# Stick-breaking remainders from a high and a low part of L, with a feature half in front of them

**Profiler page.** The page is one execution under the profiler, slowest core; times in us unless marked ns, Lnnn a source line. Parts: engine busy times, 40 slices in busy tenths (PEclk is TensorE's granted clock), DMA queues, the critical chain, the costliest instruction groups (busy, mean ns, idle before and its releaser), DMA issues.

```text
span 1618.7 us, 30649 instructions
## 1 busy us (share of the span) xinstructions
PE 1556.1 (96%) x11772; PEld 1415.8 (87%) x11772; DVE 883.4 (55%) x1534; ACT 683.5 (42%) x995; POOL 276.4 (17%) x474
## 2 busy tenths in 40 slices
PE   6999989999999999999999998899999999999998
PEld 5787746999999999999977776479999999999998
DVE  6668884245555553222857688624455555432345
ACT  4444556244444442224443444644444444322241
POOL 3420340111111110100115105202111111101000
PEclk8999999999999999999999999999999999999999
DMA  5233144123333233322222511332233323333221
GB/s 166 66 99 87 34 142 110 53 66 91 91 90 89 80 87 100 92 81 85 79 69 77 138 40 58 105 98 86 72 91 91 91 78 91 98 88 92 84 70 61
DMA packets 225719, 140.24 MB, mean 87 GB/s; under 512 B 13122, under 2 KB 219604, under 8 KB 225552
## 3 DMA queue, kind: packets, MB, share of 16 engines
q1 hardware_dynamic: 223220, 133.46, 28.3%
q0 software_dynamic: 2400, 5.42, 1.0%
HBM read 131.21 MB, written 7.65 MB: 86 GB/s over the span
## 4 chain that ended last, share of the span: by engine, by line
PE 79%; DVE 13%; ACT 3%; issue 3%; POOL 1%; DMA 0%; DVEq 0%; SPq 0%; ACTq 0%; POOLq 0%
PE ps L1714 23%; PE ps L1716 22%; PE ps L1715 22%; DVE score L1379 3%; DVE m L1376 3%; DVE w_L L1270 2%; PE ps L2065 1%; PE ps L1994 1%; DVE Lb L1451 1%; PE ps L1741 1%; PE ps L1797 1%; PE ps L1905 1%; PE ps L1767 1%; PE ps L2149 1%; PE ps L1907 1%
## 5 line engine op out<-in xcount | busy, mean ns | idle before, releaser
L1714 PE MATMUL ps<-bH,w_H 128*128 128x272 f32 x1664 | 481.1, 289 | 4.7 <-DVE w_L L1270 3.2
L1270 DVE TENSOR_TENSOR w_L<-w_raw,w_H 128x1024 fp32r<-128x1024 f32 (+4 forms) x236 | 257.6, 1100 | 414.1 <-ACT w_H L890 411.3
L1716 PE MATMUL ps<-bH,w_L 128*128 128x272 f32 x1664 | 479.6, 288 | 0.0
L1715 PE MATMUL ps<-bL,w_H 128*128 128x272 f32 x1664 | 477.9, 287 | 0.0
L890 ACT ACTIVATE w_H<-w_raw 128x1024 fp32r<-128x1024 f32 (+4 forms) x236 | 220.1, 943 | 270.1 <-PE ps L1716 269.4
L1714 PEld LDWEIGHTS ps<-bH,w_H 128*128 128x128 f32 x1664 | 312.6, 188 | 6.3 <-DVE w_L L1270 4.1
L1715 PEld LDWEIGHTS ps<-bL,w_H 128*128 128x128 f32 x1664 | 313.6, 188 | 0.1
L1716 PEld LDWEIGHTS ps<-bH,w_L 128*128 128x128 f32 x1664 | 312.6, 188 | 0.0
L1714 PE MATMUL ps<-actH,w_H 128*128 128x272 f32 x704 | 204.2, 290 | 0.0
L1716 PE MATMUL ps<-actH,w_L 128*128 128x272 f32 x704 | 203.8, 289 | 0.0
L1715 PE MATMUL ps<-actL,w_H 128*128 128x272 f32 x704 | 202.7, 288 | 0.0
(11 more groups left out here) (343 smaller groups left out, 2326.6 us busy)
## 6 DMA issues: line engine op xcount, KB each, us to landing
w_raw<-in_w_up SPq DMA_DIRECT2D x88, 512.0 KB, 3.7
w_raw<-in_w_down SPq DMA_DIRECT2D x32, 512.0 KB, 3.9
w_raw<-in_w_in SPq DMA_DIRECT2D x24, 512.0 KB, 5.0
w_raw<-in_w_ple_gate SPq DMA_DIRECT2D x16, 512.0 KB, 3.9
w_raw<-in_w_down SPq DMA_DIRECT2D x16, 384.0 KB, 3.4
w_raw<-in_w_out SPq DMA_DIRECT2D x16, 320.0 KB, 3.5
w_raw<-in_w_in SPq DMA_DIRECT2D x8, 452.0 KB, 4.0
w_raw<-in_w_in SPq DMA_DIRECT2D x8, 384.0 KB, 3.6
```

Source lines behind the costliest of these rows:

```text
L1270: ins = dve.tensor_tensor(w_L[u % SPLIT][:, a:b], w_raw[raw_slot(l, u)][:, a:b], w_H[u % SPLIT][:, a:b].bitcast(F32), ALU.subtract)
L1714: pe.matmul(out, wh, xh, start=start, stop=False)
L1715: pe.matmul(out, wh, xl, start=False, stop=False)
L1716: return pe.matmul(out, wl, xh, start=False, stop=stop)
```

**Old kernel.**

- median of the runs: 1617.29 us
- profiled execution: 1620.47 us, span 1618.7 us
- TensorE busy: 1556.1 us, 96% of the span
- VectorE busy: 883.4 us, 55%
- ScalarE busy: 683.5 us, 42%
- chain that ended last, by engine: PE 79%, DVE 13%, ACT 3%, issue 3%

**Task.**

```python
def stick_breaking_block(q_pos, q, k, v, k_pos):
    z = jnp.einsum('bqhd,bshd->bhqs', q, k).astype(jnp.float32) * q.shape[-1] ** -0.5
    strict = (k_pos[None, :] < q_pos[:, None])[None, None]
    log_rem = jnp.where(strict, jax.nn.log_sigmoid(-z), 0.0)
    rev = lax.cumsum(log_rem, axis=3, reverse=True)
    log_a = jnp.where(strict, z + rev, -jnp.inf)
    a = jnp.exp(log_a).astype(v.dtype)
    return jnp.einsum('bhqs,bshd->bqhd', a, v)
```

**Modification.** After the clamp ScalarE copies L into an fp32r tile `L_high`, and VectorE subtracts that from L into `L_low`. The remainders are made from both, with fp32r casts of the triangle and of the block of -1, which VectorE makes once in each layer. On TensorE the first half of the feature block `2q + 4` goes in front of the remainders, and the second half is cut in two around the product with V. On VectorE the eviction of the feature block goes between the two clamps of a pair, and the two subtractions behind them. On ScalarE the two copies go ahead of the next weight split.

```diff
+                def stick_high(h):
+
+                    act.wait_ge(b_dve, at(b_dve, 4 * (h // 2) + h % 2 + 1))
                     if h >= 2:
                         act.wait_ge(b_o, at(b_o, h - 1))
+                    copy(L_high[:, h % 2, :], Lb[:, h % 2, :]).then_inc(b_act, 1)
...
                     r1 = stick_exp(e1)
                     stick_ln(e0, r0)
                     stick_ln(e1, r1)
-                    split(U_F + 2 * q + 5)
...
+                    stick_high(e0)
+                    stick_high(e1)
+                    split(U_F + 2 * q + 5)
...
+                for i, m in enumerate((ntri, nones)):
+                    ins = dve.tensor_copy(con_r[:, P * i:P * i + P], m)
...
+                def stick_low(h):
+
+                    dve.wait_ge(b_act, at(b_act, 4 * (h // 2) + h % 2 + 3))
+                    lo(L_low[:, h % 2, :], Lb[:, h % 2, :], L_high[:, h % 2, :]).then_inc(b_dve, 1)
...
                 select(1, 6, 11)
                 stick_max(0)
+                feature_out(3)
                 stick_max(1)
-                feature_out(3)
+                stick_low(0)
+                stick_low(1)
                 split(17)
...
                 def remainders(h):
 
-                    pe.wait_ge(b_max, at(b_max, h + 1))
-                    for i in range(4):
-                        mm = pe.matmul(bz(h, i), ntri, b_blk(Lb, h, i), start=False, stop=i == 3, skip_group_check=True)
-                        for j in range(i + 1, 4):
-                            pe.matmul(bz(h, i, P * (j - i)), nones, b_blk(Lb, h, j), start=False, stop=j == 3, skip_group_check=True)
+                    pe.wait_ge(b_dve, at(b_dve, 4 * (h // 2) + h % 2 + 3))
+                    for part in (L_high, L_low):
+                        for i in range(4):
+                            mm = pe.matmul(bz(h, i), ntri_r, b_blk(part, h, i), start=False, stop=False, skip_group_check=True)
+                    for part in (L_high, L_low):
+                        for i in range(3):
+                            for j in range(i + 1, 4):
+                                mm = pe.matmul(bz(h, i, P * (j - i)), nones_r, b_blk(part, h, j), start=False,
+                                               stop=part is L_low and j == 3, skip_group_check=True)
                     mm.then_inc(b_tri, 1)
...
                     feature(2 * q + 3, 0)
                     feature(2 * q + 3, 1)
+                    if q < 2:
+                        feature(2 * q + 4, 0)
                     remainders(2 * q)
                     if q < 2:
                         remainders(2 * q + 1)
-                        feature(2 * q + 4, 0)
+                        feature(2 * q + 4, 1, 0, 4)
                         b_out(q)
-                        feature(2 * q + 4, 1)
+                        feature(2 * q + 4, 1, 4, KD)
```

More of the change, by code:

```diff
@@ L217, in build @@
         stick.close()
+        stick = ExitStack()
+        L_low = sb("L_low", [P, 2, LW], F32R, stick)
+        L_high = sb("L_high", [P, 2, LW], F32R, stick)
+        stick.close()
+        stick = ExitStack()
+        sb("stick_skip", [P, 9896], F32, stick)
+        con_r = sb("con_r", [P, 2 * P], F32R, stick)
+        stick.close()
         soft = ExitStack()
@@ L327, in build @@
         pooled_ok, y_mm, y_hi, y_lo = sg("pooled_ok", 2), sg("y_mm", 2), sg("y_hi", 2), sg("y_lo", 2)
-        b_z, b_ln, b_max = sg("b_z", 6), sg("b_ln", 6), sg("b_max", 6)
+        b_z, b_act, b_dve = sg("b_z", 6), sg("b_act", 12), sg("b_dve", 12)
         b_tri, b_exp, b_o, b_cp, b_hi, b_lo = sg("b_tri", 6), sg("b_exp", 6), sg("b_o", 6), sg("b_cp", 2), sg("b_hi", 3), sg("b_lo", 3)
@@ L361, in build @@
         ident = con[:, C_ID:C_ID + P]
+        ntri_r, nones_r = con_r[:, 0:P], con_r[:, P:2 * P]
         ntri, nones, mean = con[:, C_NTRI:C_NTRI + P], con[:, C_NONE:C_NONE + P], con[:, C_ONE:C_ONE + P]
@@ L1041, in stick_ln @@
                     act.wait_ge(act_step, steps.value(raised))
-                    act.activation(Lb[:, h % 2, :], Lb[:, h % 2, :], ACT.Ln, bias=one).then_inc(b_ln, 1)
+                    act.activation(Lb[:, h % 2, :], Lb[:, h % 2, :], ACT.Ln, bias=one).then_inc(b_act, 1)
+                def stick_high(h):
+                    act.wait_ge(b_dve, at(b_dve, 4 * (h // 2) + h % 2 + 1))
+                    if h >= 2:
+                        act.wait_ge(b_o, at(b_o, h - 1))
+                    copy(L_high[:, h % 2, :], Lb[:, h % 2, :]).then_inc(b_act, 1)
                 def stick_weights(h):
                     act.wait_ge(b_tri, at(b_tri, h + 1))
-                    if h >= 2:
-                        act.wait_ge(b_o, at(b_o, h - 1))
                     act.activation(Ab[:, h % 2, :], bz_all(h), ACT.Exp).then_inc(b_exp, 1)
@@ L1445, in _ @@
                 split(16)
+                for i, m in enumerate((ntri, nones)):
+                    ins = dve.tensor_copy(con_r[:, P * i:P * i + P], m)
                 def stick_max(h):
-                    dve.wait_ge(b_ln, at(b_ln, h + 1))
-                    dve.scalar_tensor_tensor(Lb[:, h % 2, :], Lb[:, h % 2, :], 44.0, bz_all(h), ALU.min, ALU.max).then_inc(b_max, 1)
+                    dve.wait_ge(b_act, at(b_act, 4 * (h // 2) + h % 2 + 1))
+                    dve.scalar_tensor_tensor(Lb[:, h % 2, :], Lb[:, h % 2, :], 44.0, bz_all(h), ALU.min, ALU.max).then_inc(b_dve, 1)
+                def stick_low(h):
+                    dve.wait_ge(b_act, at(b_act, 4 * (h // 2) + h % 2 + 3))
+                    lo(L_low[:, h % 2, :], Lb[:, h % 2, :], L_high[:, h % 2, :]).then_inc(b_dve, 1)
                 def stick_lo(q):
@@ L1468, in _ @@
                 stick_max(2)
+                feature_out(5)
                 stick_max(3)
-                feature_out(5)
+                stick_low(2)
+                stick_low(3)
                 split(19)
@@ L1477, in _ @@
                 stick_max(4)
+                feature_out(7)
                 stick_max(5)
-                feature_out(7)
+                stick_low(4)
+                stick_low(5)
                 split(21)
```

**Estimate beforehand.** The prediction took VectorE to bound the changed stage: 17.4 us of subtractions plus 0.6 of casts minus 2 of slack make 16 us slower, so 1633 us, range 1626 to 1644; TensorE's saving was nearly all off the path.

**Effect.** Slower: a run takes 1.5% more time than it did.

The kernel after takes 1640.53 us (median of 4 runs, 1639.61 to 1644.43) against 1616.97 us before: ratio 1.0151, 95% interval 1.0133 to 1.0168, that is 23.6 us slower. The profiled execution took 1644.43 us, its span 1642.7 us.

What follows compares the result with a forecast made beforehand.

Steps and rivals of the forecast that it cites:

- The stage is bound by VectorE: Changed stage, 158 to 213 us: VectorE busy 24.49 of 29, 10.90 of 12, 12.25 of 14 us; TensorE's work pulled along.
- TensorE saves about 2 us a head: Remainders on TensorE: about 4.5 us per head falls to 2.5, twelve times, 24 us, nearly all off the path.
- Twelve subtractions cost 17.4 us: VectorE's new subtraction of 1280 elements per head: 1.45 us each, twelve make 17.4 us, on the path.
- the slack: End of the stage: VectorE's 0.56 us softmax wait plus small waits ahead, perhaps 1 us a layer, 2 us taken off.
- a lost clock: TensorE, now waiting some microseconds, may lose clock; no size given, it only widens the range upward.
- The two casts of constants: VectorE's casts of constants add about 0.3 us in each layer, 0.6 us in the sum.
- ScalarE's copies have room: ScalarE gets one copy per head, which has room; nothing was added to the sum for it.

**Why the prediction was right about the direction, and what it missed.**

The main cause: in this stage VectorE sets the pace, and the change adds to its path. Six subtractions of 128x1280 elements in each layer hold it for 9.5 us, and for another 2.7 us it waits for feature blocks that TensorE now makes later and at a lower clock. The stage from the first exponential to the softmax grew by 12.1 us in each of the two layers (in the first from 79.47 to 91.60 us), 24.3 us in all against a measured loss of 23.6 us. Under the subtractions a second hold lies hidden, a split of weights that ScalarE now makes behind its copies. Leaving out the subtractions alone brought 1640.5 only down to 1636.7 us; with that split put back ahead of the copies as well it was 1620.0 us, where the kernel before stands at 1617.8.

- **The stage is bound by VectorE: right.** The prediction read this from VectorE being busy nearly without a gap, and from the chain of waits, though TensorE looked fuller over the whole span (96% busy against 55%). With slower fp32 products put back alone the kernel took 1645.4 us, only 5 us more with overlapping runs, although they hold TensorE some 19 us longer.
- **TensorE saves about 2 us a head: nearly right.** By the distance of the starts a head's remainders went from 4.35 to 2.75 us, 1.6 us a head and 19 us in all against an estimate of 24 us. The estimate's 4.5 us for a head before ran to the end of the last record, where the next product had already started. TensorE spent the gain idle: 5.3 us ahead of one feature block and 5.1 us ahead of another, in each layer.
- **Twelve subtractions cost 17.4 us: right but for one in each layer.** They cost 1.42 us each by the distance of starts (2.84 us a pair). In each layer the sixth was stretched to 2.52 us, so that the sum is 19.1 us.
- **The step that failed is the slack, 2 us to be taken off.** The prediction counted VectorE's small waits as room. The main one stayed: the wait before the softmax maximum was 0.56 us before and after. Instead 2.7 us of new waits in each layer came on top, for feature blocks that TensorE began late, after standing idle, and ran at half its clock at first. With throw-away matmuls in that idle time the clock stayed at full speed, the waits were gone, and the kernel took 1633.2 us. The prediction named a lost clock only as a width of the range, and the measured 1640.5 us lies in that upper part. The sum that the traces bear out is 19.1 us of subtractions and 5.4 us of waits, where the prediction had 16 us. Undoing the order of the feature halves and of the evictions removed the same waits (1635.1 us), though TensorE's clock fell then too, at another place: it cost time where VectorE stood waiting for the slow product.
- **The two casts of constants, 0.6 us in the sum, cost nothing.** They stand ahead of the first clamp, where VectorE still waits for ScalarE's logarithm (0.72 us after the change, 1.00 us before).
- **ScalarE's copies have room: wrong, though it didn't show in the sum.** The copies were put ahead of the split of the next weights, and VectorE's next operation needs that split. With the subtractions left out alone VectorE waited 2.29 us for the split at each pair, 6.9 us a layer, which is why the kernel still took 1636.7 us. In the change these waits lie hidden under the subtractions. Moving the split ahead alone gave nothing (1643.4 us); both together gave 1620.0 us.

With both holds gone the stage is still 2.85 us longer than before in the first layer and 2.45 us in the second. In the first, 2.6 us of that are seen in VectorE's timeline: a wait of 1.04 us for a feature block, one of 0.42 us for a copy of ScalarE's, and two operations that took 1.1 us longer than before. No run took these out one by one.

**What to carry to other kernels.**

A faster product is worth nothing where the engine that prepares its operands sets the pace: price the split into high and low parts on that engine first, at the length that the profile shows for an operation of this shape. When an operation is moved in a queue, look for who waits for what now stands behind it: two holds in the same place hide each other, and taking out one shows nothing until the other is out too. And TensorE time saved in the middle of a stage can cost again, when the idle time lets its clock fall for the products that come next and another engine stands waiting for these.

**What the runs showed of the hardware that had not been expected.**

The last subtraction of each layer took 2.52 us in place of 1.49 us. GpSimd worked beside it, and its short operations were drawn out too. GpSimd's timeline of the kernel after, the same three lines of code twice:

```profile
203.80 1.24 POOL L801 TENSOR_TENSOR pooled<-pooled,u_p 64x496 f32<-64x496 f32 x1 [0.18 <-POOL first L797]
205.01 0.25 POOL L802 TENSOR_TENSOR pooled<-pooled,u_s 64x32 f32<-64x32 f32 x1
205.23 0.22 POOL L803 TENSOR_TENSOR pooled<-first,u_p 64x16 f32<-64x16 f32 x1
...
207.95 2.55 POOL L801 TENSOR_TENSOR pooled<-pooled,u_p 64x496 f32<-64x496 f32 x1 [0.18 <-POOL first L797]
210.46 1.50 POOL L802 TENSOR_TENSOR pooled<-pooled,u_s 64x32 f32<-64x32 f32 x1
211.92 1.20 POOL L803 TENSOR_TENSOR pooled<-first,u_p 64x16 f32<-64x16 f32 x1
```

Beside VectorE's subtractions (207.91 to 211.85 us) an operation of 0.25 us took 1.50 us. The Trainium skill, "SBUF — State Buffer", section "SBUF: two separate sides", says of the port pair that VectorE and GpSimd share that whichever starts first holds it for a whole instruction and the other is blocked until then; for VectorE operations with two inputs in SBUF this holds only against a GpSimd operation that reads SBUF. These rows agree: both sides were stretched by 1.0 to 1.3 us, about one operation of the other. No run moved GpSimd's work away to test it. With other timing another operation was hit: where the fp32 products were put back, the third pair's subtractions took 2.91 us, and the low part of the weights behind them took 2.25 us in place of 1.22 us.

The clock after an idle stretch is told by the windows above: 0.50 for 5.7 us behind 5.3 us without a matmul, then 0.98. The Trainium skill, "TensorE: Matmul & The Clock Gate", Part 1, lists two states, 1.2 and 2.4 GHz, and calls the lower one idle or cold; the trace agrees, with 0.50 behind the idle stretch.
